# Norm weights moved into the evictions, and a residual done two blocks at a time, behind a feed-forward layer

## The chip, the cores and the metric

The kernel runs on one core of one Trainium2 chip. The metric is the device time of one execution in microseconds (us). The engines are PE (TensorE, with PEld its weight loads), DVE (VectorE), ACT (ScalarE), POOL (GpSimd) and SP, whose queue issues most DMAs.

## The reference, cut to what matters

Two transformer layers run one after the other on 512 tokens of width 1024 (and 16 extra ones in the first layer). The stretch in question is the end of the first layer and the start of the second:

```python
y = (jax.nn.gelu(gate, approximate=True) * val) @ w_ffn_out      # 2816 -> 1024
h = h + rmsnorm(y, norm_ffn_post)                                # y / rms(y) * weights
...
mod = c_act @ w_ada + b_ada                                      # second layer
u = modulate(rmsnorm_2(h, norm_mix_g), sh_m, sc_m)
proj = u @ w_in                                                  # 1024 -> ...
```

## The kernel before, in words

Everything is kept with the 1024 features as 8 blocks of 128 partitions and the tokens along the free dimension. A product with a weight matrix takes the weights in units of 128x1024 values. Each unit is loaded into `raw` (SP's queue, L384; four slots, so unit n waits until unit n-4 is used), ACT copies it rounded into `whi` (`hi_through`, L1244), POOL subtracts the two into `wlo` (L450), and PE makes three products for every block: whi with the high part of the activations, whi with the low part, wlo with the high part (L525). PE starts a unit only when POOL has made its `wlo` (`unit_ready`).

`ffn_out` is the product with `w_ffn_out`. It has 8 output tiles (c = 0 to 7) and three units for each, with 8, 8 and 6 blocks: tile c uses units 3c, 3c+1 and 3c+2 of this group. Tiles 0 to 6 are made whole, 512 columns at a time. Tile 7 is made in two halves of 256 columns, so that its first half runs through units 21, 22 and 23 at twice the pace (8, 8 and 6 blocks of three matmuls of 256 columns). For each of the first seven tiles ACT does, in its own order: it rounds units up to 3c+4, waits for the tile, copies it from PSUM (`G`) into `m2` (L1592), rounds unit 3c+5, and squares `m2` into one of two buffers (`square`, L1260). The square waits until DVE has added the square of tile c-1:

```python
if norm in ADDED:
    act.wait_ge(s["sq_added"], added_before(norm) + k + 1 - depth)   # depth = 2
act.activation(scratch(norm)[0][:, k % depth, 0:W], src, ACT.Square).then_inc(s["sq_done"], 1)
```

DVE adds the squares (`add_square`, L1857). Between those additions it does the steps of the second layer's modulation (`ada_step`, L2249 and L2251), a fixed number of them ahead of each addition; each waits for its load (`ada_in`, L414), and SP's queue issues these loads behind the load of the unit whose turn it is, so also behind PE's progress. Before it adds the square of tile 5, DVE does the two steps whose loads are issued behind unit 23's load.

After tile 7's first half, ACT squares and copies it (L1282, L1615), PE sums the squares over partitions (L481, L486), ACT makes the reciprocal root (L1291 Ln, L1299 Exp), and DVE does the residual of that half (256 columns): for each of the 8 blocks a product m2 x weight x root into PSUM (L2295), and an addition to `h` (L2300). A product waits for the addition just before it, because of its two PSUM buffers. ACT squares each block of `h` for the next norm as it is added (`mix2_square`, L1605), and PE sums those (L1046). The same follows for the second half. Then ACT issues two small DMAs (L1635, L1636), DVE normalises and modulates `h` step by step (L1827, L1835) with ACT's high parts (L1307), and PE starts the second layer's first products, which wait for those steps. DVE's first step waits for all of `h` and for the first half's root of the next norm (`mix2_root`, L1314 and L1321).

Of the kernel before, what the change touches and what calls it, by code (L numbers as in the profile page):

```python
# [8 lines left out]
ALU = mybir.AluOpType  # L9
ACT = mybir.ActivationFunctionType  # L10
AX = mybir.AxisListType

P = 128
D = 1024
KD = D // P
SEQ = 512
META = 16
# [124 lines left out]
def build(nc, wstream, ada, hT, vecs, consts, masks, scanm, bias, up, out):  # L142
    ctx = ExitStack()
    with ctx:

        def sb(name, shape, at, dt=F32):
            return nc.alloc_sbuf_tensor_at(name, shape, dt, offset=at)
# [7 lines left out]
        s = Signals()  # L155
# [3 lines left out]
        h = sb("h", [P, KD, T], at); at += KD * T * 4  # L159
# [17 lines left out]
        def v(name, k=0, n=1):  # L177
            return vec[:, VCOL[name] + k:VCOL[name] + k + n]
# [77 lines left out]
        m2 = sb("m2", [P, KD, SEQ], U_AT)  # L256
# [7 lines left out]
        sqh = sb("sqh", [P, 2, KD, SEQ // 2], U_AT + 16384)  # L264
# [38 lines left out]
        G = ctx.enter_context(nc.psum_tensor("G", [P, 2, 2, 512], F32))  # L303
# [18 lines left out]
        HW = SEQ // 2  # L322
# [12 lines left out]
        def added_before(norm):  # L335

            i = ADDED.index(norm)
            return (KD - 2) * i + (1 if i else 0)
# [5 lines left out]
        def unadded(norm):  # L344

            return sum(1 for n, (r, _w) in NORMS.items() if n not in ADDED and r < NORMS[norm][0])
# [20 lines left out]
        def square_depth(norm):  # L367
            return 3 if norm == "mix_pre" else 2
# [867 lines left out]
        def _(act):  # L1236
# [14 lines left out]
            def square(norm, k, src):  # L1251
                r, W = NORMS[norm]
                depth = square_depth(norm)
                if k >= depth:

                    if norm in ADDED:
                        act.wait_ge(s["sq_added"], added_before(norm) + k + 1 - depth)
                    else:
                        act.wait_ge(s["sq_used"], KD * unadded(norm) + k - 1)
                act.activation(scratch(norm)[0][:, k % depth, 0:W], src, ACT.Square).then_inc(s["sq_done"], 1)  # L1260
# [284 lines left out]
            for i in range(7):  # L1545
                t = T0["w_o"] + i
# [4 lines left out]
            t = T0["w_o"] + 7  # L1551
            for half in range(2):
                cols = slice(FT // 2 * half, FT // 2 * (half + 1))
# [34 lines left out]
            for c in range(KD - 1):  # L1588
                t = T0["ffn_out"] + c
                hi_through(U0["ffn_out"] + 3 * c + RING)  # L1590
                act.wait_ge(s["unit_used"], U0["ffn_out"] + 3 * c + 3)
                act.activation(m2[:, c, :], G[:, t % 2, 0, :], ACT.Copy).then_inc(s["evac_done"], 1)  # L1592
                act.wait_ge(s["evac_done"], t + 1)
                hi_through(U0["ffn_out"] + 3 * c + RING + 1)
                square("ffn_post", c, m2[:, c, :])
            t = T0["ffn_out"] + KD - 1
            hi_through(U0["u2"])

            def mix2_square(half, k):

                if half == 0:
                    act.wait_ge(s["h_half"], k + 1)
                else:
                    act.wait_ge(s["h_done"], KD + k + 1)
                act.activation(sqh[:, half, k, :], h[:, k, META + HW * half:META + HW * half + HW], ACT.Square)\  # L1605
                    .then_inc(s["sqh_done" if half == 0 else "sq_done"], 1)

            for half in range(2):
                cols = slice(HW * half, HW * half + HW)
                if half == 0:  # L1610
                    act.wait_ge(s["tile_half"], HALF_TILES + HALVED.index("ffn_post") + 1)
                else:
                    act.wait_ge(s["unit_used"], U0["ffn_out"] + 3 * KD)
                square_half("ffn_post", half, G[:, t % 2, half, 0:HW])
                act.activation(m2[:, KD - 1, cols], G[:, t % 2, half, 0:HW], ACT.Copy)\  # L1615
                    .then_inc(s["half_step" if half == 0 else "evac_done"], 1)
                if half == 0:
                    act.wait_ge(s["modv_done"], 1)
                else:
                    mix2_square(0, 5)  # L1620
                    mix2_square(0, 6)
                root_half("ffn_post", half, (B4[:, 2, 0:HW], G[:, t % 2, 0, 0:HW])[half])
                if half == 0:
                    act.wait_ge(s["ada_used"], ADA_EARLY)
                    for k in range(5):
                        mix2_square(0, k)
            mix2_square(0, 7)
            hi_through(U0["u2"] + 1)
            for k in range(KD):
                mix2_square(1, k)  # L1630
                if k == 2:
                    hi_through(U0["u2"] + 2)
                if k == 4:
                    mix2_root(0)
            act.dma_start(dtab[:, :], consts[:, 3 * P:3 * P + 896]).then_inc(s["dtab_in"], 16)  # L1635
            act.dma_start(caus[:, :], consts[:, 2 * P:3 * P]).then_inc(s["caus_in"], 16)  # L1636
# [16 lines left out]
            n, t = U0["ki2"], T0["ki2"]  # L1653
# [6 lines left out]
            for i in range(4):  # L1660
                evac("q2", i, q2[:, i, :], W=SEQ, scale=64 ** -0.5)
                if i == 1:
                    act.wait_ge(s["wi2_ps"], 1)
                    act.activation(wi2[:, :, :], G[:, 0, 1, 0:32].rearrange("p (a n) -> p a n", a=4), ACT.Copy,
                                   scale=8 ** -0.5).then_inc(s["wi2_done"], 1)
# [97 lines left out]
            for i in range(4):  # L1763
                for br in range(2):
                    hi_through(U0["proj2"] + 2 * i + br + RING - 1)
                for ct in range(2):
                    c = 2 * i + ct
# [39 lines left out]
        def _(dve):  # L1807
# [350 lines left out]
            for f in range(5):  # L2158
# [5 lines left out]
                if f >= 1:  # L2164
                    q = f - 1
# [7 lines left out]
            for k in range(KD + 2):  # L2173
# [5 lines left out]
                if 1 <= k <= KD:  # L2179
                    q = k - 1  # L2180
                    dve.wait_ge(s["normed"], q + 1)
                    dve.tensor_tensor(h[:, q, FT0:T], h[:, q, FT0:T], ub2[:, q % 2, 0:FT], ALU.add).then_inc(s["h_done"], 1)
                if k >= 2:
                    q = k - 2
# [96 lines left out]
            t = T0["ffn_out"] + KD - 1  # L2281
            for half in range(2):
                cols, hcols = slice(HW * half, HW * half + HW), slice(META + HW * half, META + HW * half + HW)
                if half == 0:
                    dve.wait_ge(s["half_step"], HALF_SQUARED["ffn_post"] + 2)
                    factor, added = B4[:, 2, 0:HW], s["h_half"]
                else:
                    dve.wait_ge(s["rstd_done"], NORMS["ffn_post"][0] + 1)
                    dve.wait_ge(s["h_half"], KD)
                    factor, added = G[:, t % 2, 0, 0:HW], s["h_done"]  # L2290
                for k in range(KD + 1):
                    if k < KD:
                        if k >= 2:
                            dve.wait_ge(added, KD * half + k - 1)
                        dve.scalar_tensor_tensor(G[:, 1 - t % 2, k % 2, 0:HW], m2[:, k, cols], v("ffn_post", k), factor,  # L2295
                                                 ALU.mult, ALU.mult).then_inc(s["normed"], 1)
                    if k >= 1:
                        q = k - 1
                        dve.wait_ge(s["normed"], KD * (half + 1) + q + 1)
                        dve.tensor_tensor(h[:, q, hcols], h[:, q, hcols], G[:, 1 - t % 2, q % 2, 0:HW], ALU.add)\  # L2300
                           .then_inc(added, 1)
            normalise("mix2", 0)
            link(dve.memset(z2[:, :, 0:CONV_W - 1], 0.0))
            def gated_u(j):
# [7 lines left out]
            for j, k in order:  # L2312
                z, w = z2[:, j, k:k + SEQ], v("w_dw", 4 * k + j)
# [136 lines left out]
            for i in range(4):  # L2450
# [3 lines left out]
                for ct in range(2):  # L2454
                    c = 2 * i + ct
                    proj_ready(2 * i, ct)
                    dve.tensor_tensor(yab[:, ct, :], proj_bank(4 * i + ct), sgb[c // 4][:, c % 4, :], ALU.mult).then_inc(s["evac_done"], 1)
                for ct in range(2):
                    c = 2 * i + ct
# [4 lines left out]
                for ct in range(2):  # L2464
                    c = 2 * i + ct
# [45 lines left out]
            for p in range(JF):  # L2511
                dve.wait_ge(s["evac_done"], T0["ffn_in2"] + 2 * p + 2)
                gated(p, JF)
                if 4 <= p <= 18 and p % 2 == 0:
                    k = p // 2 - 2
# [132 lines left out]
```

## Time and profile before

| | |
|---|---|
| time, median of 3 runs | 1452.77 us (1452.45 to 1454.73) |
| the profiled execution's own time | 1450.83 us |
| its span | 1449.0 us |
| its mean granted clock of TensorE | 0.998 |
| PE busy | 98% of the span |

The span is what the profile shows, from its first to its last instruction; the time holds 1.83 us more around it. Times in rows are microseconds from the span's start; L12 is line 12 of the kernel before. A release in brackets tells for how long the engine sat idle before the instruction and what ended it.

### The profile page before, as it was taken

How to read it: one execution, taken by the hardware profiler on the slowest of the kernel's cores; microseconds unless marked ns; L12 is line 12 of the kernel's file. 1: busy time of each engine (PE TensorE's matmuls, PEld its weight loads, DVE VectorE, ACT ScalarE, POOL GpSimd, SP SyncE). 2: the span in 40 equal slices, each digit the busy share in tenths (PEclk: the TensorE clock that was granted, in tenths of full speed). 3: DMA queues.
4: the chain of work that ended last, by engine and by line, in shares of the span. 5: the costliest groups of instructions: out<-in, count | busy, mean ns of one | idle time of the engine just before them, and what ended most of it. 6: DMA issues, size and time to landing. Idle time of an engine off the chain costs nothing.

```text
span 1449.0 us, 21152 instructions
## 1 busy us (share of the span) xinstructions
PE 1426.3 (98%) x8888; PEld 1232.9 (85%) x8888; DVE 814.3 (56%) x1169; ACT 557.0 (38%) x880; POOL 536.2 (37%) x227
## 2 busy tenths in 40 slices
PE   9999999999999999999999999999999999999997
PEld 8988887999999999889788767678878888888887
DVE  6942655256666666446799689854463343432123
ACT  6533444453322323223523474464343332333221
POOL 2421211424443443543344323314434443545441
PEclk9999999999999999999999999999999999999999
DMA  7210220212222225876232212112223343322332
GB/s 255 88 59 30 86 72 30 88 59 88 94 96 88 95 96 204 289 259 223 72 102 92 86 59 88 59 44 96 93 74 131 102 144 118 117 100 90 107 111 87
DMA packets 44829, 154.75 MB, mean 107 GB/s; under 512 B 4992, under 2 KB 7808, under 8 KB 44736
## 3 DMA queue, kind: packets, MB, share of 16 engines
q1 hardware_dynamic: 44080, 150.79, 30.6%
q10 hardware_dynamic: 656, 2.62, 0.6%
q8 instruction: 70, 1.15, 0.3%
q14 instruction: 23, 0.19, 0.0%
HBM read 151.17 MB, written 2.10 MB: 106 GB/s over the span
## 4 chain that ended last, share of the span: by engine, by line
PE 88%; DVE 8%; ACT 2%; issue 2%; DMA 0%; SPq 0%; DVEq 0%; ACTq 0%
PE G L525 79%; DVE scb L2354 1%; DVE small L2352 1%; PE G L842 1%; PE B L803 1%; PE B L1128 1%; PE G L750 1%; PE B L1152 1%; PE B L1100 1%; DVE G L1827 1%; PE G L1139 0%; PE B L820 0%; DVE rstd L1857 0%; PE B L495 0%; DVE kend L1935 0%
## 5 line engine op out<-in xcount | busy, mean ns | idle before, releaser
L450 POOL TENSOR_TENSOR wlo<-raw,whi 128x1024 fp32r<-128x1024 f32 x222 | 535.7, 2416 | 889.7 <-ACT whi L1244 889.7
L1244 ACT ACTIVATE whi<-raw 128x1024 fp32r<-128x1024 f32 x224 | 236.4, 1056 | 279.7 <-DMA raw<-wstream 169.6
L525 PE MATMUL G<-xhi,whi 128*128 128x512 f32 (+1 forms) x692 | 273.5, 395 | 2.0 <-DVE xlo L1835 1.8
L525 PE MATMUL G<-xhi,wlo 128*128 128x512 f32 (+1 forms) x692 | 267.4, 386 | 0.0
L525 PE MATMUL G<-xlo,whi 128*128 128x512 f32 (+1 forms) x692 | 266.9, 386 | 0.0
L525 PE MATMUL G<-uhi,whi 128*128 128x258 f32 (+3 forms) x1200 | 257.9, 289 | 3.9 <-DVE ulo L2167 0.8
L525 PE MATMUL G<-ulo,whi 128*128 128x258 f32 (+3 forms) x1200 | 250.8, 283 | 0.0
L525 PE MATMUL G<-uhi,wlo 128*128 128x258 f32 (+3 forms) x1200 | 250.2, 282 | 0.0
L525 PEld LDWEIGHTS G<-uhi,whi 128*128 128x128 f32 x1200 | 188.9, 189 | 16.7 <-issue 13.5
L525 PEld LDWEIGHTS G<-ulo,whi 128*128 128x128 f32 x1200 | 189.2, 189 | 0.0
L525 PEld LDWEIGHTS G<-uhi,wlo 128*128 128x128 f32 x1200 | 189.0, 189 | 0.0
L525 PEld LDWEIGHTS G<-xhi,whi 128*128 128x128 f32 x692 | 129.9, 188 | 44.5 <-issue 15.0
L525 PEld LDWEIGHTS G<-xhi,wlo 128*128 128x128 f32 x692 | 129.9, 188 | 26.8
L525 PEld LDWEIGHTS G<-xlo,whi 128*128 128x128 f32 x692 | 130.1, 188 | 24.7
L525 PE MATMUL G<-yhi,whi 128*128 128x512 f32 (+1 forms) x396 | 145.4, 367 | 0.0
L525 PE MATMUL G<-yhi,wlo 128*128 128x512 f32 (+1 forms) x396 | 144.8, 366 | 0.0
L525 PE MATMUL G<-ylo,whi 128*128 128x512 f32 (+1 forms) x396 | 144.7, 365 | 0.0
L2227 DVE TENSOR_TENSOR yf<-tv,tg 128x512 f32<-128x512 f32 x22 | 27.9, 1267 | 130.3 <-ACT tg L1332 130.3
L525 PEld LDWEIGHTS G<-yhi,wlo 128*128 128x128 f32 x396 | 74.7, 189 | 12.1
L525 PEld LDWEIGHTS G<-ylo,whi 128*128 128x128 f32 x396 | 74.7, 189 | 12.1
L525 PEld LDWEIGHTS G<-yhi,whi 128*128 128x128 f32 x396 | 74.7, 189 | 11.9
L2326 DVE SCALAR_TENSOR_TENSOR B<-z,vec,B 128x512 f32<-128x512 f32 x116 | 80.0, 752 | 1.1
(355 smaller groups left out, 1679.0 us busy)
## 6 DMA issues: line engine op xcount, KB each, us to landing
raw<-wstream SPq DMA_DIRECT2D x225, 512.0 KB, 3.3
ada_in<-ada SPq DMA_DIRECT2D x40, 512.0 KB, 5.9
ada_late<-ada SPq DMA_DIRECT2D x8, 512.0 KB, 3.7
h<-hT SPq DMA_DIRECT2D x8, 264.0 KB, 3.2
out<-res SPq DMA_DIRECT2D x8, 256.0 KB, 2.2
biasn<-bias SPq DMA_DIRECT2D x2, 960.0 KB, 8.3
biasn<-bias ACTq DMA_DIRECT2D x2, 960.0 KB, 4.7
scan_keep<-scanm SPq DMA_DIRECT2D x1, 528.0 KB, 6.8
```

Of the source, the lines that this page charges most:

```text
L450: pool.tensor_tensor(wlo[:, i, :], raw[:, i, :], whi[:, i, :].bitcast(F32), ALU.subtract)\
L525: ins = pe.matmul(dst[:, x, 0:xw], w[:, slot, b * P:(b + 1) * P], u[:, k, off + x0:off + x0 + xw], start=(first and i == 0 and j == 0), st ...
L750: last = pe.matmul(G[:, 1, par, hp * P + x * CHUNK:hp * P + x * CHUNK + cn], S[par * DK:(par + 1) * DK, d, c, hp, :], qdec[par * DK:(par + ...
L803: last = pe.matmul(B4[:, par, 0:8 * W + META], qna[par * DH:(par + 1) * DH, hp, META + P * a:META + P * (a + 1)], kna[par * DH:(par + 1) * ...
L842: last = pe.matmul(G[par * DH:(par + 1) * DH, 1, hp % 2, a * P:(a + 1) * P], vna[:, tile, hh * DH:(hh + 1) * DH], pt[:, st % 2, par, b * P ...
L1100: pe.matmul(B4[:, e % 4, 0:P * (b + 1)], qi2[par * 64:(par + 1) * 64, j // 2, P * b:P * (b + 1)], ki2[par * 64:(par + 1) * 64, 0:P * (b + ...
L1128: last = pe.matmul(B4[:, par, 0:P * (b + 1)], q2[par * 64:(par + 1) * 64, m, P * b:P * (b + 1)], k2[par * 64:(par + 1) * 64, m, 0:P * (b + ...
L1152: last = pe.matmul(B4[par * 64:(par + 1) * 64, 2 + b % 2, m * P:(m + 1) * P], v2[:, c, hh * 64:(hh + 1) * 64], pt2[r % 2][:, par, c * P:(c ...
L1244: act.activation(whi[:, m % RING, :], raw[:, m % RING, :], ACT.Copy).then_inc(s["unit_hi"], 1)
L1827: dve.scalar_tensor_tensor(normed_bank(i)[:, 0:w], h[:, k, META + c0:META + c0 + w], gain, B4[:, 2, c0:c0 + w], ALU.mult, ALU.mult).then_i ...
L2227: dve.tensor_tensor(y, value, tg[:, x, :], ALU.mult).then_inc(s["yf_done"], 1)
L2326: dve.scalar_tensor_tensor(B4[:, j, :], z, w, B4[:, j, :], ALU.mult, ALU.add).then_inc(s["tap_done"], 1)
```

## The change

It has three parts, all around the residual of the first layer's feed-forward. ACT's copy of a tile into `m2` multiplies by the norm's weights (a scale from a vector), and the square is taken from the tile in PSUM, ahead of the copy; the copy thereby comes behind the square's wait for DVE, and the rounding of unit 3c+5 behind both. DVE's product is a plain product of two tensors over two blocks (512 columns), with the root read twice, and so is its addition: 4 pairs in place of 8 blocks for each half. The next norm's squares are taken over two blocks too, and `mix2_root(0)` and the roundings between them stay at nearly the same places.

```diff
--- before.py
+++ after.py
@@ -1589,21 +1589,20 @@
                 t = T0["ffn_out"] + c
                 hi_through(U0["ffn_out"] + 3 * c + RING)
                 act.wait_ge(s["unit_used"], U0["ffn_out"] + 3 * c + 3)
-                act.activation(m2[:, c, :], G[:, t % 2, 0, :], ACT.Copy).then_inc(s["evac_done"], 1)
-                act.wait_ge(s["evac_done"], t + 1)
+                square("ffn_post", c, G[:, t % 2, 0, :])
+                act.activation(m2[:, c, :], G[:, t % 2, 0, :], ACT.Copy, scale=v("ffn_post", c)).then_inc(s["evac_done"], 1)
                 hi_through(U0["ffn_out"] + 3 * c + RING + 1)
-                square("ffn_post", c, m2[:, c, :])
             t = T0["ffn_out"] + KD - 1
             hi_through(U0["u2"])
 
-            def mix2_square(half, k):
+            def mix2_square(half, p):
 
                 if half == 0:
-                    act.wait_ge(s["h_half"], k + 1)
-                else:
-                    act.wait_ge(s["h_done"], KD + k + 1)
-                act.activation(sqh[:, half, k, :], h[:, k, META + HW * half:META + HW * half + HW], ACT.Square)\
-                    .then_inc(s["sqh_done" if half == 0 else "sq_done"], 1)
+                    act.wait_ge(s["h_half"], 2 * p + 2)
+                else:
+                    act.wait_ge(s["h_done"], KD + 2 * p + 2)
+                act.activation(sqh[:, half, 2 * p:2 * p + 2, :], h[:, 2 * p:2 * p + 2, META + HW * half:META + HW * half + HW],
+                               ACT.Square).then_inc(s["sqh_done" if half == 0 else "sq_done"], 2)
 
             for half in range(2):
                 cols = slice(HW * half, HW * half + HW)
@@ -1612,25 +1611,24 @@
                 else:
                     act.wait_ge(s["unit_used"], U0["ffn_out"] + 3 * KD)
                 square_half("ffn_post", half, G[:, t % 2, half, 0:HW])
-                act.activation(m2[:, KD - 1, cols], G[:, t % 2, half, 0:HW], ACT.Copy)\
+                act.activation(m2[:, KD - 1, cols], G[:, t % 2, half, 0:HW], ACT.Copy, scale=v("ffn_post", KD - 1))\
                     .then_inc(s["half_step" if half == 0 else "evac_done"], 1)
                 if half == 0:
                     act.wait_ge(s["modv_done"], 1)
                 else:
-                    mix2_square(0, 5)
-                    mix2_square(0, 6)
+                    mix2_square(0, 2)
                 root_half("ffn_post", half, (B4[:, 2, 0:HW], G[:, t % 2, 0, 0:HW])[half])
                 if half == 0:
                     act.wait_ge(s["ada_used"], ADA_EARLY)
-                    for k in range(5):
-                        mix2_square(0, k)
-            mix2_square(0, 7)
+                    for p in range(2):
+                        mix2_square(0, p)
+            mix2_square(0, 3)
             hi_through(U0["u2"] + 1)
-            for k in range(KD):
-                mix2_square(1, k)
-                if k == 2:
+            for p in range(4):
+                mix2_square(1, p)
+                if p == 0:
                     hi_through(U0["u2"] + 2)
-                if k == 4:
+                if p == 1:
                     mix2_root(0)
             act.dma_start(dtab[:, :], consts[:, 3 * P:3 * P + 896]).then_inc(s["dtab_in"], 16)
             act.dma_start(caus[:, :], consts[:, 2 * P:3 * P]).then_inc(s["caus_in"], 16)
@@ -2288,17 +2286,18 @@
                     dve.wait_ge(s["rstd_done"], NORMS["ffn_post"][0] + 1)
                     dve.wait_ge(s["h_half"], KD)
                     factor, added = G[:, t % 2, 0, 0:HW], s["h_done"]
-                for k in range(KD + 1):
-                    if k < KD:
-                        if k >= 2:
-                            dve.wait_ge(added, KD * half + k - 1)
-                        dve.scalar_tensor_tensor(G[:, 1 - t % 2, k % 2, 0:HW], m2[:, k, cols], v("ffn_post", k), factor,
-                                                 ALU.mult, ALU.mult).then_inc(s["normed"], 1)
-                    if k >= 1:
-                        q = k - 1
-                        dve.wait_ge(s["normed"], KD * (half + 1) + q + 1)
-                        dve.tensor_tensor(h[:, q, hcols], h[:, q, hcols], G[:, 1 - t % 2, q % 2, 0:HW], ALU.add)\
-                           .then_inc(added, 1)
+                for p in range(KD // 2 + 1):
+                    if p < KD // 2:
+                        if p >= 2:
+                            dve.wait_ge(added, KD * half + 2 * (p - 1))
+                        dve.tensor_tensor(G[:, 1 - t % 2, p % 2, :].rearrange("p (k w) -> p k w", k=2), m2[:, 2 * p:2 * p + 2, cols],
+                                          factor.unsqueeze(1).broadcast_to([P, 2, HW]), ALU.mult).then_inc(s["normed"], 2)
+                    if p >= 1:
+                        q = p - 1
+                        pair = h[:, 2 * q:2 * q + 2, hcols]
+                        dve.wait_ge(s["normed"], KD * (half + 1) + 2 * q + 2)
+                        dve.tensor_tensor(pair, pair, G[:, 1 - t % 2, q % 2, :].rearrange("p (k w) -> p k w", k=2), ALU.add)\
+                           .then_inc(added, 2)
             normalise("mix2", 0)
             link(dve.memset(z2[:, :, 0:CONV_W - 1], 0.0))
             def gated_u(j):
```

## Rows read from the trace of the kernel before

**Rows 1.** The page, its part 4: the chain that ended last, shares by engine.
```profile
PE 88%; DVE 8%; ACT 2%; issue 2%; DMA 0%; SPq 0%; DVEq 0%; ACTq 0%
```
**Rows 2.** Timeline of ACT around tiles 4 and 6 (start, duration, instruction, idle before).
```profile
638.59 0.60 ACT L1592 ACTIVATE m<-G 128x512 f32<-128x512 f32 x1 [2.31 <-PE G L525]
...
669.40 0.60 ACT L1592 ACTIVATE m<-G 128x512 f32<-128x512 f32 x1 [4.96 <-PE G L525]
670.03 1.06 ACT L1244 ACTIVATE whi<-raw 128x1024 fp32r<-128x1024 f32 x1
674.15 0.63 ACT L1260 ACTIVATE sq<-m 128x512 f32<-128x512 f32 x1 [3.06 <-DVE rstd L1857]
674.69 1.04 ACT L1244 ACTIVATE whi<-raw 128x1024 fp32r<-128x1024 f32 x1
```
**Rows 3.** Timeline of PE in the last tile, its first half: first and forty-ninth matmul.
```profile
669.20 0.28 PE L525 MATMUL G<-yhi,whi 128*128 128x256 f32 x1
...
674.95 0.28 PE L525 MATMUL G<-yhi,whi 128*128 128x256 f32 x1
```
**Rows 4.** Timeline of POOL, the low parts of two units.
```profile
655.32 2.40 POOL L450 TENSOR_TENSOR wlo<-raw,whi 128x1024 fp32r<-128x1024 f32 x1 [3.75 <-ACT whi L1244]
...
671.17 2.40 POOL L450 TENSOR_TENSOR wlo<-raw,whi 128x1024 fp32r<-128x1024 f32 x1 [4.25 <-ACT whi L1244]
```
**Rows 5.** Timeline of DVE around the squares' additions of tiles 3, 4 and 5.
```profile
642.66 0.68 DVE L1857 TENSOR_TENSOR rstd<-rstd,sq 128x512 f32<-128x512 f32 x1
...
656.94 1.33 DVE L1857 TENSOR_TENSOR rstd<-rstd,sq 128x512 f32<-128x512 f32 x1
...
671.99 1.29 DVE L2251 SCALAR_TENSOR_TENSOR B<-ada_in,small,B 128x1024 f32<-128x1024 f32 x1 [0.39 <-DMA ada_in<-ada]
673.18 0.94 DVE L1857 TENSOR_TENSOR rstd<-rstd,sq 128x512 f32<-128x512 f32 x1
```
**Rows 6.** Timeline of the SP queue: the load that DVE's last two steps wait for.
```profile
665.69 0.91 SPq L414 DMA_DIRECT2D ada_in<-ada  x2
```
**Rows 7.** ACT's instructions with a scale from a vector, by form.
```profile
L1346 ACT ACTIVATE uhi<-h,vec 128x528 fp32r<-128x528 f32 x8 | 5.8, 723 | 0.1
```
**Rows 8.** Stretches: length, busy PE, PEld, DVE, ACT, POOL; clock, DMA share, GB/s.
```profile
927.00:930.00 3.00, 1.56 (x15) 1.02 (x13) 2.96 (x4) 0.78 (x3) 0.88 (x1) 1.00 0.01 3
1440.00:1443.40 3.40, 1.54 (x8) 0.74 (x6) 0.69 (x2) 1.31 (x3) 0.00 (x0) 1.00 0.01 2
1443.40:1449.00 5.60, 0.00 (x0) 0.00 (x0) 3.05 (x8) 0.00 (x0) 0.00 (x0) 0.50 0.56 187
```
**Rows 9.** The chain of work that ended last, around the second half's residual.
```profile
688.31 0.37 ACT rstd L1291
...
689.12 0.88 DVE G L2295 x2
...
695.76 0.89 DVE G L1827 x2
...
704.91 7.35 PE G L525 x30
```
**Rows 10.** Timeline of DVE: blocks of 256 columns, and blocks of 516 earlier.
```profile
302.28 0.69 DVE L2182 TENSOR_TENSOR h<-h,ub 128x516 f32<-128x516 f32 x1
302.89 0.76 DVE L2186 SCALAR_TENSOR_TENSOR ulo<-h,vec,uhi 128x516 fp32r<-128x516 f32 x1
...
689.91 0.41 DVE L2300 TENSOR_TENSOR h<-h,G 128x256 f32<-128x256 f32 x1
690.36 0.49 DVE L2295 SCALAR_TENSOR_TENSOR G<-m,vec,G 128x256 f32<-128x256 f32 x1
```
**Rows 11.** Timeline of ACT and its queue behind the last squares.
```profile
695.43 0.75 ACT L1605 ACTIVATE sqh<-h 128x256 f32<-128x256 f32 x2 [0.16 <-DVE h L2300]
...
696.14 0.45 ACTq L1636 DMA_DIRECT2D caus<-consts  x1
696.69 0.47 ACT L1307 ACTIVATE xhi<-G,small 128x256 fp32r<-128x256 f32 x1 [0.51 <-DVE G L1827]
```

## Prediction

> **What bounds the kernel now.** I read the page first: PE holds 88% of the chain that ended last, DVE 8% of it [rows 1]. So a microsecond counts only where PE waits, or where the chain leaves PE. I then read the chain around the changed lines. It stays on PE until the last tile is done, passes at 688.31 to ACT's root and at 689.12 to DVE's residual of the second half, reaches DVE's first normalising step at 695.76, and comes back to PE only at 704.91 [rows 9]. The second half's residual, 689.12 to 695.76, is therefore on the path. The first half's is not: it runs beside PE's work on the second half.
>
> The second thing to see is in the timelines of ACT, POOL and PE ahead of that. Tile 7's first half begins on PE at 669.20, and its forty-ninth matmul, the first one of unit 23, begins at 674.95 without a wait [rows 3]. ACT rounded that unit at 670.03, right behind the copy of tile 6, and POOL took it from 671.17 to 673.57 [rows 2, 4]. So the unit was ready 1.4 us before it was needed. ACT's square of tile 6 came only at 674.15, after sitting 3.06 us for DVE's addition of the square before it [rows 2]. DVE was late because of a load: the step at 671.99 waited for one issued behind PE's progress at 665.69 [rows 5, 6].
>
> **The change, part by part.**
>
> *Square ahead of the copy.* The old order let ACT copy the tile and round the next unit before it waited for DVE. Now both are queued behind the wait, and POOL and then PE wait for the rounding. For tile 6:
>
> DVE's loads and steps don't move, so the addition starts at 673.18. Before, it took 0.94 and ended at 674.12, which is POOL's end, 673.57, plus 0.55; the one at 656.94 ended at 658.27, again POOL's end of 657.72 plus 0.55. The one at 642.66 took 0.68 [rows 4, 5]. With POOL no longer at work there, I take 0.68: the addition ends at 673.86 and the square starts at 673.89 (0.03 behind it, as at 674.15).
>
> A 512-column square lets the next instruction start 0.54 later (674.15 to 674.69) [rows 2]: the copy starts at 674.43. The copy was 0.60 [rows 2]; with a scale from a vector it is nearer to 0.68 (a 528-column one is 0.72 from SBUF [rows 7], the plain 512-column square from SBUF 0.63 [rows 2]), of which some 0.60 pass before the next. So unit 23's rounding starts at 675.03 in place of 670.03.
>
> From the start of a rounding to POOL's start are 1.14 (670.03 to 671.17), and POOL needs 2.40 [rows 2, 4]: the unit is ready at 678.57, and PE goes on at about 678.6. It needed it at 674.95 [rows 3]. **PE loses 3.65 us**, with nothing else queued on it that could run, since its instructions are in order. The bounds: 3.4, if the copy's scale is free and the restart costs nothing, and 4.2, if the addition still takes 0.94 and the load lands 0.3 later.
>
> The Trainium skill's page "GPSIMD Engine Reference", section "1. Specifications", says that VectorE instructions with two SBUF inputs contend with GpSimd for its SBUF interface; the three additions above agree, and without that rule the stall would be 3.9 us.
>
> Earlier tiles get the same new order. There it is hidden, because a whole tile has twice the columns in every matmul. The half tile needs 5.75 us for its first 48 [rows 3]; a whole one needs about twice that, less some start-up for each matmul, say 10.8, until its third unit is needed. Of tile 4, done at 638.59 with its addition done at 643.34 [rows 2, 5], the same sum (0.03 + 0.54 + 0.60 + 1.14 + 2.40 = 4.71) gives a unit ready at 648.05, needed at 649.4. I cost those tiles at nothing; the cover is 1.4 us.
>
> *The clock.* No wait of PE before was as long as 3.6 us. The last stretch shows what a lull does: PE was busy 1.54 of the 3.40 us up to 1443.40 at a granted clock of 1.00, and from there the clock is 0.50, which is 1.2 of 2.4 GHz, to the end [rows 8]. At 927 to 930 PE was busy 1.56 of 3.00 us and the clock stayed at 1.00 [rows 8]. A PE idle for 3.65 us on end is nearer to the first: I expect the clock to fall during the stall or soon after. What it costs until it rises again no row shows. At least 5.6 us were spent at 0.50 [rows 8]; as long a stretch of dense matmuls would lose half of it, 2.8 us. The lower bound is nothing. I take 1.6, a little above the middle, since all the work after the stall is dense and on the path.
>
> The Trainium skill, "TensorE: Matmul & The Clock Gate", section "HAM oscillation — how this bites in real kernels", warns of just this: an idle gap that is long enough sends the array back to half its clock, and sustained work has to lift it again. By the page the clock is lost here, which gives the forecast's 1456.7; by the row at 927 it may be kept, which gives the first rival's 1455.1.
>
> *The residual over pairs.* Before, a block costs a product that lets the next start 0.39 to 0.40 later, and an addition of 0.41 plus 0.04 until the product that waits for it (689.91 to 690.36) [rows 9, 10]: 0.845 a block. A tensor-tensor of 516 columns is 0.69, and the next starts 0.61 later [rows 10]. The new product and addition are both of this kind at 512 columns. The second half becomes product, product, addition, product, addition, product, addition, addition: 0.61 + 0.61 + 0.73 + 0.61 + 0.73 + 0.61 + 0.61 + 0.69 = 5.20, against 6.64 from 689.12 to 695.76: **1.44 less** until DVE may go on. In the first half it saves the same, and hides it: that half now ends 2.4 us before the second begins.
>
> Part of it is given back on ACT. Its last square is now 512 columns, and starts when ACT comes free behind the next norm's root and the third pair (about 0.2 us behind the last addition). Behind it stand the two DMA issues, the last of them 0.45, and only then the first high part at 696.69, though DVE's product for it had been done since about 696.25 [rows 11]. From the start of the last of the old squares (about 695.77) to 696.69 are 0.92; from the new last square, at 694.52 on the old time scale, that gives 695.44. So the high part moves by **1.25 to 1.3**, and I take 1.3 for the chain down to 704.91. The bounds are 0.9, if the wider square also holds back the DMAs' issue by its extra 0.27, and 1.44. The root of the next norm ends about 0.3 before DVE needs it.
>
> *Squares over pairs, scale in the copy of tile 7.* The first pairs are squared while ACT would otherwise wait. In the second half's root chain the slower copy (0.08) and the one wider square in place of two cancel, and PE's sum ends last there anyway: nothing.
>
> **The sum**: + 3.65 + 1.6 - 1.3 = + 3.95 us, so 1450.83 + 3.95 = 1454.8 for the profiled execution. The median stands 1.94 above that execution: 1452.77 + 3.95 = **1456.7**. Everything after 704.91 hangs on PE's first products and moves with them.
>
> **The rivals.**
>
> *The stall without the clock.* The lull is too short or falls so that the clock stays at 1.00. For it: the row at 927 [rows 8]. Then + 3.65 - 1.3 = + 2.35: 1455.1.
>
> *No stall, only the gain.* Its place is unit 23 on PE, its price the 3.65 and the clock. It decides this way if the rounding begins by 671.36 (674.95 less 0.05, 2.40 and 1.14), and for that DVE's addition would have to be done 2.5 us before 673.86. Against it: the load issued at 665.69 sets DVE's time, and DVE still waited for it at 671.99 [rows 5, 6]. Then - 1.3: 1451.5, which is no change.
>
> *Both halves' savings count and nothing stalls.* That is 2 x 1.44 = 2.9 less, 1449.9: faster. Against it: the chain passes through the second half alone [rows 9].
>
> *Earlier tiles stall too.* If the new order costs over 1.4 us more than I reckon, the third unit is late in tiles 2 to 5 as well; at 0.5 us each that is 2 more, 1458.7. Against it: ACT and POOL both sit idle before most of these units [rows 2, 4].
>
> **How the numbers follow.** The forecast has 0.58, the stall with the clock kept 0.25, no stall 0.10, both halves 0.03, the earlier tiles 0.04. Within 0.2% (2.9 us, about what a measurement of this kernel can tell from no change) lie the no-stall case, most of the second case, and a little of the first: 0.30. Slower: 0.66. Faster: 0.04. The range runs from 1454.0, the clock kept with the smallest stall (3.4) and the largest gain (1.44), less 0.7 for what the medians of before leave open, to 1459.1, a stall of 4.2, the clock's 2.8 and a gain of 0.9 with 0.2 to spare. It leaves out no stall, both halves and some edges, under 0.2 in all.
>
> **What would show it.** A wait of PE of about 3.6 us for POOL's low part near 675, with the square of tile 6 ahead of its copy on ACT and the rounding behind both at about 675. A granted clock of 0.50 for some microseconds from about 677 on, matmuls of 256 columns at 0.24 apart instead of 0.12. The addition before the square at 0.68. Eight products and eight additions of 512 columns at 0.69, and some 5.2 us from the second half's first product to its last addition. The distance from that half's root (the Exp) to PE's products of 512 columns shorter by 1.3. The prediction is wrong if PE doesn't wait for POOL there, if DVE's addition comes much earlier, or if the wait is as I say and the clock takes far longer to come back.

## The result and the profile after

The kernel after takes 1456.89 us, median of 6 runs (1455.25 to 1458.1), and the kernel before in the same comparison 1452.0 (1450.4 to 1454.73, 6 runs). The ratio is 1.0034, 95% interval 1.0023 to 1.0044: slower by 4.9 us. In a second comparison it was 1456.07 (7 runs) against 1451.6 (17 runs), ratio 1.0032 (1.0021 to 1.0044). The profiled execution took 1458.1 us, its span is 1456.3 and its mean granted clock 0.995.

The page of after. PE's share of the last chain [rows 1] is down by two points, and the products of the feed-forward's output now have an idle time in front of them, 3.5 us, all of it put down to POOL's low part:

```profile
PE 86%; DVE 8%; ACT 2%; issue 2%; DMA 2%; POOL 0%; SPq 0%; DVEq 0%; ACTq 0%
...
L525 PE MATMUL G<-yhi,whi 128*128 128x512 f32 (+1 forms) x396 | 146.1, 369 | 3.5 <-POOL wlo L450 3.5
```

That is one wait, in the last tile. The chain that ended last now also passes through the load that DVE waits for there (DMA has 2% of the chain, 0% before; this load of 5.79 us is part of it), and from it through DVE, ACT and POOL to PE; two pieces of it:

```profile
667.76 5.79 DMA ada_in<-ada
...
677.75 2.37 POOL wlo L450
```

The timelines of DVE, ACT, POOL and PE around it (start, duration, instruction, idle before):

```profile
673.58 1.29 DVE L2249 SCALAR_TENSOR_TENSOR B<-ada_in,small,B 128x1024 f32<-128x1024 f32 x1 [0.39 <-DMA ada_in<-ada]
674.77 0.68 DVE L1855 TENSOR_TENSOR rstd<-rstd,sq 128x512 f32<-128x512 f32 x1
...
675.55 0.60 ACT L1260 ACTIVATE sq<-G 128x512 f32<-128x512 f32 x1 [9.35 <-DVE rstd L1855]
676.05 0.68 ACT L1593 ACTIVATE m<-G,vec 128x512 f32<-128x512 f32 x1
676.62 2.00 ACT L1244 ACTIVATE whi<-raw 128x1024 fp32r<-128x1024 f32 x2
...
677.75 2.36 POOL L450 TENSOR_TENSOR wlo<-raw,whi 128x1024 fp32r<-128x1024 f32 x1 [9.01 <-ACT whi L1244]
...
676.43 0.28 PE L525 MATMUL G<-yhi,wlo 128*128 128x256 f32 x1
680.16 0.39 PE L525 MATMUL G<-yhi,whi 128*128 128x256 f32 x1 [3.45 <-POOL wlo L450]
...
680.75 0.37 PE L525 MATMUL G<-ylo,whi 128*128 128x256 f32 x1
680.91 0.42 PE L525 MATMUL G<-yhi,wlo 128*128 128x256 f32 x1
681.13 0.41 PE L525 MATMUL G<-yhi,whi 128*128 128x256 f32 x1
...
684.12 0.33 PE L525 MATMUL G<-yhi,wlo 128*128 128x256 f32 x1
684.28 0.28 PE L525 MATMUL G<-yhi,whi 128*128 128x256 f32 x1
```

Read it down. DVE waits for its load as before and adds the square from 674.77. ACT was idle for 9.35 us, the first 4.8 of them until the tile itself was done (about 671.0) and the other 4.55 for DVE's addition, and only then squares, copies and rounds unit 23 at 676.62. POOL begins at 677.75, and PE, whose last matmul of unit 22 began at 676.43, goes on at 680.16. Before, the rounding stood ahead of the wait [rows 2], and POOL was done in time [rows 3, 4]. From 680.75 on PE's matmuls are 0.21 us apart in place of 0.12, until 684.12. The stretches say the same by their clock (the columns are those of [rows 8]):

```profile
676.00:680.00 4.00, 0.71 (x6) 0.51 (x5) 3.40 (x5) 2.62 (x4) 2.25 (x1) 1.00 0.29 118
680.00:684.00 4.00, 3.83 (x20) 3.84 (x21) 2.65 (x3) 0.07 (x1) 2.45 (x2) 0.60 0.02 4
684.00:688.00 4.00, 4.00 (x32) 3.90 (x32) 0.00 (x0) 1.28 (x4) 0.00 (x0) 0.97 0.00 0
```

Behind it, in the second half's residual, DVE and then ACT:

```profile
695.93 1.29 DVE L2293 TENSOR_TENSOR G<-m,G 128x512 f32<-128x512 f32 x2 [2.28 <-ACT G L1299]
697.14 0.68 DVE L2299 TENSOR_TENSOR h<-h,G 128x512 f32<-128x512 f32 x1
697.92 0.70 DVE L2293 TENSOR_TENSOR G<-m,G 128x512 f32<-128x512 f32 x1
698.53 0.68 DVE L2299 TENSOR_TENSOR h<-h,G 128x512 f32<-128x512 f32 x1
699.31 0.70 DVE L2293 TENSOR_TENSOR G<-m,G 128x512 f32<-128x512 f32 x1
699.92 1.28 DVE L2299 TENSOR_TENSOR h<-h,G 128x512 f32<-128x512 f32 x2
701.23 0.49 DVE L1825 SCALAR_TENSOR_TENSOR G<-h,small,B 128x256 f32<-128x256 f32 x1
...
700.72 1.20 ACT L1604 ACTIVATE sqh<-h 128x512 f32<-128x512 f32 x2
701.31 0.33 ACTq L1633 DMA_DIRECT2D dtab<-consts  x1
701.67 0.46 ACTq L1634 DMA_DIRECT2D caus<-consts  x1
702.23 0.84 ACT L1307 ACTIVATE xhi<-G,small 128x256 fp32r<-128x256 f32 x2 [0.31 <-DVE G L1825]
```

Four products and four additions of 512 columns stand where there were eight and eight of 256 [rows 9, 10]; from the first product to the first normalising step are 5.30 us, against 6.64 before. The last square, the two DMA issues and the first high part follow on ACT in the old order [rows 11].

Distances between the starts of the same instructions, in each kernel's own trace, make the account. A is tile 7's first product on PE (669.20 in before, 670.80 in after), B the first product of the modulation's sums behind its first half (L1031), C the first product of the second half's residual on DVE, D PE's first product of 512 columns in the next layer (704.91 in before).

| kernel | A to B | B to C | C to D | A to D | D to the end |
|---|---|---|---|---|---|
| before | 9.35 | 10.57 | 15.79 | 35.71 | 744.09 |
| after | 14.55 | 10.58 | 14.53 | 39.66 | 745.84 |
| after, second profile | 14.23 | 10.58 | 14.52 | 39.33 | 744.14 |
| round first | 9.35 | 10.59 | 14.50 | 34.44 | |
| order only | 14.08 | 10.56 | 15.79 | 40.43 | 744.19 |
| fed, 14 products | 13.13 | 10.58 | 14.52 | 38.23 | 744.19 |
| fed, 6 products | 14.20 | 10.60 | 14.51 | 39.31 | 744.27 |
| pairs in the second half | 9.36 | 10.59 | 14.51 | 34.46 | |
| addition first | 9.36 | 10.58 | 14.51 | 34.45 | |
| DMAs later | 9.36 | 10.58 | 14.11 | 34.05 | |
| before, DMAs later | 9.35 | 10.56 | 15.45 | 35.36 | |

From A to D after is 3.95 us longer than before: 5.20 more from A to B, 1.26 less from C to D. The rest of its 7.3 us of span lies elsewhere (1.60 ahead of A, 1.75 behind D), which the last section comes to.

### The profile page after: what moved, and what is told of

Read it like the earlier page. It is cut to its first block, busy times and chain, and to the rows that moved or that the text cites. A ratio compares the mean times of both kernels' runs of the same rounds, so it can differ in the third digit from the quotient of the medians.

```text
span 1456.3 us, 21145 instructions
## 1 busy us (share of the span) xinstructions
PE 1430.0 (98%) x8888; PEld 1236.5 (85%) x8888; DVE 813.5 (56%) x1153; ACT 554.7 (38%) x872; POOL 536.0 (37%) x227
## 4 chain that ended last, share of the span: by engine, by line
PE 86%; DVE 8%; ACT 2%; issue 2%; DMA 2%; POOL 0%; SPq 0%; DVEq 0%; ACTq 0%
PE G L525 77%; DMA raw<-wstream 1%; DVE scb L2353 1%; DVE small L2351 1%; PE G L842 1%; PE B L803 1%; DMA ada_in<-ada 1%; PE B L1128 1%; PE G L750 1%; PE B L1152 1%; PE B L1100 1%; DVE kend L1933 0%; DVE G L1825 0%; DVE rstd L1855 0%; PE G L1139 0%
```

## The experiments

**Rounding first** (label round_first): after, with the rounding of unit 3c+5 back ahead of the square's wait, and nothing else undone.

```diff
                 act.wait_ge(s["unit_used"], U0["ffn_out"] + 3 * c + 3)
+                hi_through(U0["ffn_out"] + 3 * c + RING + 1)
                 square("ffn_post", c, G[:, t % 2, 0, :])
                 act.activation(m2[:, c, :], G[:, t % 2, 0, :], ACT.Copy, scale=v("ffn_post", c)).then_inc(s["evac_done"], 1)
-                hi_through(U0["ffn_out"] + 3 * c + RING + 1)
```

> The changed kernel with one line moved: ACT rounds unit 3c+5 as soon as the tile is done, ahead of the square that waits for DVE; square, scaled copy and the pairs stay. My theory (PE waits for unit 23 because its rounding is queued behind the square): no wait of PE for POOL, the clock stays at 1.00 there, and what is left is the gain of the pairs, so 1.3 us less than before (1450.7 where before is 1452.0), and from the second half's square on ACT to PE's first product of 512 columns 16.6 to 16.7 us as in the changed kernel, against 17.92 before. Rival (the stall comes from the slower, later copy itself, or from DVE's later squares): the wait of some 3.5 us stays, and the time stays near 1456.9.

Measured: 1450.22 us (11 runs) against 1451.66, ratio 0.9991 (0.9982 to 1.0). Its ACT timeline:

```profile
670.05 1.06 ACT L1244 ACTIVATE whi<-raw 128x1024 fp32r<-128x1024 f32 x1 [4.94 <-PE G L525]
674.24 0.60 ACT L1260 ACTIVATE sq<-G 128x512 f32<-128x512 f32 x1 [3.12 <-DVE rstd L1855]
...
675.30 1.06 ACT L1244 ACTIVATE whi<-raw 128x1024 fp32r<-128x1024 f32 x1
```

Unit 23 is rounded at 670.05 again, and the square sits for DVE with nothing that PE needs behind it. The whole of A to B came back, 9.35, and A to D is 1.27 less than in before. So the loss of after is the place of one rounding. What else the change does is a small gain, 1.27 us on this path; the medians have 1.4, with an interval that just reaches 1.0.

**The order alone** (order_only): before, with the square taken from PSUM ahead of the plain copy and the rounding behind both; single blocks and DVE's weights as they were.

```diff
                 act.wait_ge(s["unit_used"], U0["ffn_out"] + 3 * c + 3)
+                square("ffn_post", c, G[:, t % 2, 0, :])
                 act.activation(m2[:, c, :], G[:, t % 2, 0, :], ACT.Copy).then_inc(s["evac_done"], 1)
-                act.wait_ge(s["evac_done"], t + 1)
                 hi_through(U0["ffn_out"] + 3 * c + RING + 1)
-                square("ffn_post", c, m2[:, c, :])
```

> The kernel before with the new order alone: square from the tile in PSUM, then the copy (no scale), then the rounding of unit 3c+5; DVE's residual over single blocks as before. My theory: PE waits 3.5 us for POOL in tile 7, then the clock is lost for some us (1.6 us of work), and nothing comes back: 5.1 us more than before, 1457.1. The copy without scale should make the wait 0.1 shorter. Rival (the pairs or the scale are what costs): time as before, no wait.

Measured: 1457.58 us (5 runs) against 1451.66, ratio 1.0038 (1.0026 to 1.0051). A to D is 4.72 longer than in before, all of it from A to B: a wait of 3.26 from matmul to matmul, 0.12 of it ordinary, and 1.59 for the clock. The wait is 0.47 shorter than in after; DVE's addition came 0.38 earlier after A (its load landed earlier), and the rounding starts 0.47 behind the plain copy, where it was 0.57 behind the one with the scale. With C to D unchanged at 15.79, the two parts of the change add up: the order costs, the pairs give. The expectation had 1457.1.

**The wait filled** (fed): after, with 14 products of 256 columns that nothing reads put in front of the third unit of tile 7's first half. They run while PE waits for POOL; the wait itself stays.

```diff
                         if half == 0:
+                            if x == 2 and name == "ffn_out":
+                                pe.wait_ge(s["mod_read"], 2)
+                                keep_running(7)
                             unit_ready(n)
```

> The changed kernel, with PE given 7 idle products (256 columns, fp32, into an unused part of a PSUM bank) between its second and third unit of tile 7's first half, which is where it waits; they take about 3.2 us and fit in the wait. My theory: the wait as such stays (PE's next real product at the same distance from the tile's start), but the clock stays at 1.00, and the 18 + 12 products behind it take 3.6 us and not 5.2: 1.6 us less than the changed kernel, 1455.3. Rival (the clock falls for another reason, or its loss costs nothing because another engine is the bound): no difference to the changed kernel.

Measured: 1453.53 us (11 runs), ratio 1.0013 (1.0004 to 1.0021). PE and the stretches:

```profile
675.01 0.28 PE L525 MATMUL G<-yhi,wlo 128*128 128x256 f32 x1
675.35 3.29 PE L459 MATMUL B<-vec,ones 128*128 128x256 f32 x14
678.81 0.39 PE L525 MATMUL G<-yhi,whi 128*128 128x256 f32 x1 [0.17 <-POOL wlo L450]
...
676.00:680.00 4.00, 3.83 (x23) 3.17 (x22) 3.81 (x4) 1.25 (x2) 3.62 (x2) 1.00 0.06 20
680.00:684.00 4.00, 4.00 (x34) 3.95 (x33) 1.12 (x1) 0.75 (x2) 1.10 (x1) 1.00 0.00 0
```

The distance over the wait is as long as in after (675.01 to 678.81, 3.80), and the clock stays at 1.00. A to B is 1.42 shorter than in after, although the wait is 0.07 longer. That is the clock's part measured alone, 1.4 to 1.5 us, and it is the first rival's world made by hand: it had 1455.1, a change of + 2.35, and fed is + 1.87 in its medians and + 2.52 from A to D. The median is 1.8 below the 1455.3 expected, more than the path explains; the last section comes back to that.

**Fewer products** (fed3): the same with 6 products, `keep_running(3)`, beside a second set of runs of after (after_again).

> As the kernel with 7 idle products in PE's wait, but with 3 of them, so that PE is busy for 1.3 us and idle for the last 2.2 us of the wait. If the clock is kept when PE is busy for a part of the wait, the products behind it are 0.12 us apart and the time is 1453.5 as with 7. If it needs nearly all of it, the clock falls as in the changed kernel and the time is 1.5 us more. I think the first a little likelier, since the stretch at 927 to 930 us with PE busy 52% kept the clock.

> The changed kernel unchanged, for more executions of it. By the sum of its trace (wait 3.6, clock 1.6, pairs 1.25 back) it should be 3.95 us above the kernel before, 1455.6 where that is 1451.7; if its first six executions were typical, it is 5 above, and some of its cost lies in lost clock at other places than the wait. The mean granted clock tells: each stretch of low clock of the length seen in its profile takes 0.0012 from it.

Measured: 1453.98 us (10 runs, 1452.18 to 1457.39), ratio 1.0021 (1.0012 to 1.003), against 1456.07 for after. Those seven executions of after are 4.5 us above before, between the two values expected, 3.95 and 5.

```profile
676.56 0.28 PE L525 MATMUL G<-yhi,wlo 128*128 128x256 f32 x1
676.68 1.46 PE L459 MATMUL B<-vec,ones 128*128 128x256 f32 x6
679.94 0.39 PE L525 MATMUL G<-yhi,whi 128*128 128x256 f32 x1 [1.80 <-POOL wlo L450]
...
680.88 0.38 PE L525 MATMUL G<-ylo,whi 128*128 128x256 f32 x1
...
680.00:684.00 4.00, 4.00 (x22) 4.00 (x23) 2.43 (x3) 0.57 (x2) 2.22 (x1) 0.61 0.02 4
```

In the profiled execution the clock fell all the same, 0.9 us after PE had gone on (the matmul at 680.88 is the first longer one), although PE had idled for only 1.80 us: A to D is 39.31, as in after. The expectation had thought a kept clock a little likelier. The median is 2.1 us below after's, and four of the ten executions have a mean clock of 0.998 and times of 1452.2 to 1453.8, much as those of fed, so in some of them the clock was probably kept; only one was profiled, so that is not shown. Six products are no reliable cover, 14 were. This run is inconclusive beyond that.

**Pairs in the second half only** (second_half): rounding first, with single blocks in the first half.

```diff
-                for p in range(KD // 2 + 1):
+                if half == 0:
+                    for k in range(KD + 1):
+                        if k < KD:
...
+                            dve.tensor_tensor(G[:, 1 - t % 2, k % 2, 0:HW], m2[:, k, cols], factor, ALU.mult).then_inc(s["normed"], 1)
+                        if k >= 1:
...
+                            dve.tensor_tensor(h[:, q, hcols], h[:, q, hcols], G[:, 1 - t % 2, q % 2, 0:HW], ALU.add)\
+                               .then_inc(added, 1)
+                else:
+                    for p in range(KD // 2 + 1):
```

> As the kernel with the rounding first, but with DVE's residual over pairs in the second half alone; in the first half it is 8 single blocks (plain products of 256 columns). My theory: the first half's residual is hidden behind PE's second half, so that the single blocks (about 0.78 us each, 6.2 us in all, still done 1.3 us before the second half's root) cost nothing, and the time is that of the kernel with the rounding first. Rival (both halves' savings count): 1 us more than that kernel, and DVE's second half begins later behind its root.

Measured: 1449.97 us (10 runs), ratio 0.9988 (0.9979 to 0.9997), against 1450.22 for round_first in the same comparison; A to D 34.46 against 34.44. The first half's pairs are worth nothing: what hides them is PE's work on the second half. This also excludes the rival in which both halves' savings count. The first half's single blocks show what the plain product alone gives:

```profile
683.99 0.43 DVE L2294 TENSOR_TENSOR G<-m,B 128x256 f32<-128x256 f32 x1
684.33 0.41 DVE L2298 TENSOR_TENSOR h<-h,G 128x256 f32<-128x256 f32 x1
684.77 0.43 DVE L2294 TENSOR_TENSOR G<-m,B 128x256 f32<-128x256 f32 x1
```

A product is 0.43 where the one with the weights was 0.49 [rows 10], and a block takes 0.78 (683.99 to 684.77) where it took 0.845. Over eight blocks that is about 0.5 of the 1.34 that the chain on DVE saves; the other 0.8 comes from the pairs.

**The addition first** (add_first): after, order on ACT as changed, but DVE adds the squares of tiles 2 to 5 ahead of the modulation's steps in place of behind them.

```diff
-                if k == KD - 2:
+                if 1 < k < KD - 1:
                     add_square("ffn_post", k)
...
-                if k < KD - 2:
+                if k == 1:
                     add_square("ffn_post", k)
```

> The changed kernel with its order on ACT kept (square, copy, rounding), but from tile 2 on DVE adds each square before it does the steps that wait for loads, not after. My theory (the order is harmful only because the square waits for an addition that stands behind a load): the square of tile 6 starts at once when the tile is done, the rounding 1.1 us later, the unit is ready some 4.7 us after the tile's end and needed at 5.75, so PE does not wait and the time is that of the kernel with the rounding first, 1450.2 to 1450.7. From tile 7's first product to the first product of 512 columns of the next layer about 34.4 us, against 39.66 in the changed kernel. Rival (the copy ahead of the rounding is itself too slow for unit 23): a wait of PE stays.

Measured: 1449.76 us (10 runs) against 1451.73, ratio 0.9988 (0.9979 to 0.9997). ACT, then POOL:

```profile
671.05 0.60 ACT L1260 ACTIVATE sq<-G 128x512 f32<-128x512 f32 x1 [4.92 <-PE G L525]
...
672.12 1.06 ACT L1244 ACTIVATE whi<-raw 128x1024 fp32r<-128x1024 f32 x1
...
673.25 2.40 POOL L450 TENSOR_TENSOR wlo<-raw,whi 128x1024 fp32r<-128x1024 f32 x1 [4.64 <-ACT whi L1244]
```

The square now waits for PE's tile and not for DVE, unit 23 is in POOL at 673.25, and A to B is 9.36, A to D 34.45 where 34.4 was expected; the median is 0.4 below the lower end of the range expected. So the square ahead of the rounding does no harm by itself. It harms because the addition it waits for stood behind a load; cut at that other end, the stall goes just as well.

**The DMAs later** (dma_later, before_dma_later): the two small DMAs that ACT issues ahead of the first high part, moved behind the last one of the loop; once on top of rounding first, once on before.

```diff
-            act.dma_start(dtab[:, :], consts[:, 3 * P:3 * P + 896]).then_inc(s["dtab_in"], 16)
-            act.dma_start(caus[:, :], consts[:, 2 * P:3 * P]).then_inc(s["caus_in"], 16)
...
                     hi_through(U0["u2"] + 3)
+            act.dma_start(dtab[:, :], consts[:, 3 * P:3 * P + 896]).then_inc(s["dtab_in"], 16)
+            act.dma_start(caus[:, :], consts[:, 2 * P:3 * P]).then_inc(s["caus_in"], 16)
```

> The kernel with the rounding first, and ACT's two small DMAs issued behind all high parts of the normalisation, not ahead of them. My theory (part of what the pairs save on DVE is given back by ACT, whose first high part stands behind its last wide square and both DMA issues): the first high part starts 5.9 us behind the second half's first product on DVE, not 6.29, and the first product of 512 columns comes 0.4 us earlier too (14.1 instead of 14.5): 0.4 us less, about 1449.8. Rival (the next norm's root or DVE sets the high part): no change.

> The kernel before with the same move of ACT's two DMAs and nothing else. DVE's product for the first high part is done 0.5 us before that part starts, so I expect it 0.4 us earlier (7.15 instead of 7.57 behind the second half's first product) and the time 0.4 us less, 1451.3. If the DMAs' issue costs ACT nothing, no difference.

Measured: 1449.54 us (11 runs) against 1451.73, ratio 0.9983 (0.9974 to 0.9992), and on before 1450.89 (11 runs), ratio 0.9998 (0.9989 to 1.0006). ACT in the first:

```profile
694.08 1.19 ACT L1604 ACTIVATE sqh<-h 128x512 f32<-128x512 f32 x2
695.18 0.83 ACT L1307 ACTIVATE xhi<-G,small 128x256 fp32r<-128x256 f32 x2
```

The high part now follows the last square at once. From C to it are 5.89 where round_first has 6.30, and A to D falls by 0.39; on before by 0.35. The issue of two DMAs did stand on the path, as the prediction had it for before; alone it is too small for the runs to show. With the rounding first it makes the fastest kernel measured here, 0.17% below before. The addition first and the pairs in the second half alone, both at 0.12%, are clear of before too, and the intervals of the three overlap.

## Why the prediction was right

The forecast was 1456.7 us and the median 1456.89. So close a hit is luck: the forecast started from 1452.77, where the comparison had 1452.0 for before, 0.8 too high, and the change is + 4.9 by the medians (and + 4.5 in the second comparison) where + 3.95 was forecast, so that two errors nearly cancel. The path around the change, on which the sum was made, gave + 3.95 (39.66 less 35.71), and + 3.62 in the second profile. Term by term:

- *The stall.* Forecast 3.65. Measured 3.73 from matmul to matmul, 3.61 without the ordinary 0.12; 3.30 in the second profile, which is below the bound of 3.4: there DVE's addition began 0.30 earlier behind A, at 3.67. The steps hold too: the addition began 3.97 after A, 3.98 in before, and took 0.68 and not 0.94, with POOL idle by then; the copy with a scale took 0.68, the square began 0.10 behind the addition's end (0.03 reckoned) and the copy 0.50 behind the square (0.54 reckoned); from the first rounding to POOL's start were 1.13. The 0.68 agrees with the Trainium skill's rule that VectorE instructions with two SBUF inputs contend with GpSimd, from "GPSIMD Engine Reference", "1. Specifications". That the order is the cause is shown by round_first and order_only, that it acts through DVE's late addition by add_first.
- *The clock.* Forecast 1.6, within 0 to 2.8. Measured 1.59 in after (14.55 less 9.35 less 3.61), 1.59 in order_only, and 1.42 by taking it away in fed. That the size is met so well is luck: 1.6 was a choice between bounds, and no row of before showed how long the clock stays low (it was some 3.4 us, 680.75 to 684.12). It came later than I had it: the clock held all through the wait and fell 0.6 us after PE had gone on, and matmuls at half clock were 0.21 apart, not 0.24. That the long wait costs the clock agrees with what the Trainium skill says in "TensorE: Matmul & The Clock Gate", "HAM oscillation — how this bites in real kernels", of idle gaps that send the array back to half its clock.
- *The pairs.* Forecast - 1.3. Measured - 1.26 in after, and - 1.27 in round_first. On DVE it was 5.30 and not 5.20: a product waiting for the addition before it began 0.78 behind that one's start (697.14 to 697.92), where I had 0.73, twice. So DVE saved 1.34 and not 1.44, and of that only 0.08 was lost behind it, where I had 0.14. The first half's pairs are hidden, as second_half shows.
- *The earlier tiles.* Forecast nothing. The page puts 3.5 us down to POOL in front of these products, and that is the one wait; none of the earlier tiles has a part in it.
- *The rivals.* A stall with the clock kept was excluded by after's own rows, and fed shows what it would have been. No stall is what round_first and add_first are, - 1.4 and - 2.0 in their medians, where the rival had - 1.3. Both halves' savings was excluded by second_half. One step against the no-stall rival is wrongly added up: between the end of the addition and the rounding stand 1.17 us of square and copy, so for a rounding at 671.36 the addition would have to end by 670.19, 3.7 us before 673.86 and not 2.5. That makes the rival less likely and leaves the sum as it is.

What the sum left out is in the medians alone, 0.9 us in either comparison (4.9 less 3.95, 4.5 less 3.62), and the last section comes to it.

## What to carry to other kernels

Before an instruction is moved on an in-order engine, list what stands behind the wait that it brings along: here one 512-column square dragged the rounding for the next weights behind another engine's load, and 1.3 us saved on DVE were paid for with 3.6 us of PE and 1.6 us of its clock. The account was possible because one timeline gave the slack (1.4 us at the half tile) and the lateness (5 us) of the same unit; compare those two for the shortest tile, not for the usual one. Savings count only where the chain leaves the bounding engine: the pairs paid in the second half and not in the first.

## What the runs showed of the hardware

*Low clock elsewhere.* The profiled execution of after lost the clock at two other places, in stretches that the change does not touch:

```profile
134.00:137.50 3.50, 3.50 (x20) 3.50 (x20) 1.37 (x3) 3.28 (x7) 2.27 (x1) 0.59 0.15 22
933.00:936.50 3.50, 1.91 (x17) 1.01 (x15) 3.43 (x5) 0.66 (x2) 0.44 (x1) 1.00 0.01 2
936.50:940.50 4.00, 4.00 (x12) 3.12 (x11) 3.07 (x5) 1.30 (x4) 0.00 (x0) 0.57 0.00 0
```

The second comes behind a lull of PE (busy 1.91 of 3.50 us), and goes with the 1.75 us that after is longer behind D (745.84, where the second profile of after, without this fall, has 744.14). The same lull stands in before, where the clock stayed at 1.00 [rows 8], and in the second profile of after the clock held there too, while the fall near 135 came again:

```profile
134.00:137.50 3.50, 3.50 (x19) 3.50 (x18) 1.38 (x3) 2.87 (x5) 2.39 (x1) 0.53 0.19 47
936.50:940.50 4.00, 4.00 (x29) 3.14 (x27) 2.38 (x4) 2.04 (x8) 0.00 (x0) 1.00 0.15 50
```

So whether such a lull costs the clock differs from execution to execution. The fall near 135 comes without a lull: from 130 to 134 us PE was busy 4.00 of 4.00 us in before and in after alike, at 1.00. It stands in six of the eleven profiled executions, those of after (twice), order_only, fed with 6 products, second_half and add_first. Two of these five kernels have no stall, and in the others it comes 540 us ahead of the stall, so the stall of the same execution isn't its cause. It goes with the 1.60 us that after is late at A: A lies at 670.4 to 671.9 us in the six, and at 669.2 to 669.9 in the other five.

The mean clock of the executions is 0.996 in after (13 runs), 0.998 in before, fed and round_first, and 0.997 in order_only and with 6 products. The stretch around the stall accounts for only a part of that: against before, fed is + 1.87 in the medians and after + 4.9 and + 4.5, so 2.6 to 3.0 less, though from A to D fed saves 1.1 to 1.4. Before itself varies with its mean clock: over 71 executions the median is 1452.2 us for the 32 at 0.997 and 1450.9 for the 39 at 0.998 and 0.999. A larger share of executions with a fall elsewhere would account for the rest in after's medians, but the kernels' one or two profiles each can't show that, and why the falls come is open.

*A tiny instruction that ended with POOL's.* DVE, behind its two last steps:

```profile
680.35 2.13 DVE L2275 TENSOR_TENSOR small<-small,vec 128x16 f32<-128x16 f32 x1
682.51 0.17 DVE L2276 SCALAR_TENSOR_TENSOR small<-small,vec 128x8 f32<-128x8 f32 x1
```

This tensor-tensor of 16 columns took 2.13 us, and 0.17 in before, in round_first and in add_first. It ended at 682.48, and POOL's two low parts, now back to back, at 682.45. The second profile of after (1.88 us) and fed with 6 products (2.19) have the same instruction long, order_only (2.29) and fed with 14 (2.28) the one of 8 columns behind it; each ended 0.02 to 0.04 us after POOL's second low part. It looks like the effect behind the 0.94 and 1.33 us of [rows 5], whose additions ended 0.55 us after POOL's; no run moved POOL's work to test it. It cost nothing here: PE's products behind the first half began at 685.35, 0.12 behind the matmul before them, without a wait.
